# RWKV feature sums on TensorE: two products of rounded and remainder rows in place of one full-precision product

## The chip, the cores and the metric

The kernel runs on one core of a Trainium2 chip. The metric is the device time of one execution, in microseconds.

## The reference, cut to what matters

One layer of a hybrid decoder: RMSNorm, one input projection, four mixers (RG-LRU, gated MLP, RWKV-7, mLSTM), a gated merge, and a SwiGLU block, for 256 prompt tokens and 64 sample tokens (T = 320 columns). In the RWKV mixer, four things are sums over the 64 features of a head:

```python
kk = kk / jnp.maximum(jnp.linalg.norm(kk, axis=-1, keepdims=True), 1e-12)
...
o = _layernorm(o, ...)   # mean and variance over the head's features
o = o + jnp.sum(r * k * p['rwkv_rk'].astype(F32), axis=-1, keepdims=True) * v
```

## The kernel before, in words

Features lie on the 128 partitions, tokens along the columns, so an activation of 512 features is four tiles of 128 x 320. A sum over the features of a head is a matmul with `ones2`, a 128 x 128 matrix with two blocks of ones.

**The large matmuls** are split by hand into single-pass numbers. A weight piece (128 x 1024) arrives by DMA in `w_raw`, ACT rounds it to `w_hi` (L1871 and others), POOL subtracts to get the remainder `w_lo` (L1460), and PE runs three products for each of its eight tiles (L1489 to L1491): 24 matmuls a piece. The three buffers are rings of four pieces: ACT rounds piece p + 3 only when piece p - 1 has been used by PE. So ACT, POOL and PE are a pipeline that is at most three pieces deep.

**The front** is the input projection: 212 pieces, two for each of 106 output blocks. When a block's two pieces are done, DVE scales it into `ev` (L2049), ACT applies a sigmoid where the block is a gate (L1835) and sends it to DRAM.

**The mixers run inside the front.** The front's order is written out by hand in `mixers_pe`: `fill(name, n)` puts n pieces between two steps of a mixer and notes in `at[name]` how many pieces are done by then; PE then waits on the mixer's semaphore. The pieces are the cover under which DVE and ACT prepare the next step. On the other engines `upto(eng, name, back)`, `full` and `was_read` first do that engine's own front work up to `at[name] - back` (ACT: L1871 and L1835; DVE: L2049) and then go on with the mixer. Every engine works strictly in its program's order, so a mixer step that waits holds up the front work behind it.

**The RWKV part**, with the number of pieces done: `C_low` at 111, three more pieces, `C_kk` five later at 119, the four sums of squares (`single`, L399, called at L532), `C_rk` six later at 125, four sums of r k rk (L536), `C_scaled` 14 later, five chunks of the recurrence, then the sample states (`C_um`, one piece before each of four), `C_mean` after one piece, four sums of the output (L688), `C_var` after one piece, four sums of squares (L691), four gate products, then the last eight pieces.

On DVE (L1205 to L1229) the inputs k, r and v are mixed one after the other, five large operations each; kk squared is made after k (L1212). Then come the scans of the decay (L1215), the wait for the first sums and a chain of reciprocal and products (L1221 to L1229), at whose end is the semaphore `C_rk`. On ACT, the sigmoids of the low-rank products (L897), the roots of the first sums (L901), then two exponentials over 128 x 1280 (L904, L905), which wait only for the scans; every change between sigmoid, root and exponential loads a table. At the end of the chunks DVE copies the output into `c_t` (L1340), and builds the masked rows for the sample states (L1346), on which PE waits (`C_um`, L679).

Of the kernel before, what the change touches and what calls it, by code (L numbers as in the profile page):

```python
# [18 lines left out]
F32 = mybir.dt.float32  # L19
F32R = mybir.dt.float32r  # L20
# [76 lines left out]
def build(nc, a):  # L97
# [3 lines left out]
    with ctx:  # L101
        def S(name):

            if name not in sems:
                sems[name] = ctx.enter_context(nc.semaphore(name))
            return sems[name]

        def sb(name, shape, dt=F32, c=ctx):
            return c.enter_context(nc.sbuf_tensor(name, shape, dt))
# [20 lines left out]
        ssum2 = sb("ssum2", [P, T])  # L130
        small = sb("small", [P, NOUT])
# [246 lines left out]
        def mixers_pe(pe, pieces):  # L378
# [16 lines left out]

            def single(lhs, rhs, *key, parts=P):

                o = bank(*key)
                filled(pe.matmul(o[0:parts, 0:T], lhs, rhs, start=True, stop=True), *key)  # L399
# [130 lines left out]
            pe.wait_ge(S("C_kk_sq"), 1)  # L530
            for h in hs:
                single(K("ones2"), c_rk[:, h, :], "C_kk_sum", h)  # L532
            fill("C_rk", 6)
            pe.wait_ge(S("C_rk"), 1)
            for h in hs:
                single(K("ones2"), c_rk[:, h, :], "C_rk_sum", h)  # L536
# [148 lines left out]
            was_read(pe, "C_o", 4)  # L685
            for h in hs:
                single(K("ones2"), c_t[:, h, :], "C_mean", h)
            fill("C_var", 1)  # L688
            pe.wait_ge(S("C_osq"), 1)
            for h in hs:  # L690
                single(K("ones2"), c_k[:, h, :], "C_var", h)  # L691
# [109 lines left out]
        def mixers_act(act, front_split):  # L801
            sc = nc.scalar

            act.wait_ge(S("A_abs"), 1)
# [8 lines left out]
            act.wait_ge(S("A_soft"), 1)  # L813
# [38 lines left out]
            act.wait_ge(S("D_abs"), 1)  # L852
            sc.activation(d_rows[:, 4, :], d_rows[:, 3, :], ACT.Exp, scale=-1.0).then_inc(S("D_exp"), 1)
            upto(act, "D_rows", 1)
            act.wait_ge(S("D_bm"), 2)
            sc.activation(d_rows[:, 5, :], d_rows[:, 5, :], ACT.Exp, scale=-1.0).then_inc(S("D_ex"), 1)
            sc.activation(d_rows[:, 6, TP:T], d_rows[:, 6, TP:T], ACT.Exp).then_inc(S("D_ex"), 1)
            act.wait_ge(S("D_ex"), 2)
# [34 lines left out]
            upto(act, "C_low")  # L893
            for h in range(4):
                for what, dst, bias in ((0, c_w, "w0"), (1, c_a, "a0")):
                    full(act, "C_lora", what, h)
                    sc.activation(dst[:, h, :], M[2 * (h % 2) + what][:, 0:T], ACT.Sigmoid,  # L897
                                  bias=V(bias, h)).then_inc(read("C_lora", what, h), 1)
# [6 lines left out]
            sc.activation(c_t, c_t, ACT.Exp, scale=EXPM05).then_inc(S("C_decay"), 1)  # L905

# [13 lines left out]
        def mixers_dve(dve, link, sync):  # L920
# [47 lines left out]

            def halves(n0, src, count):
                for c in range(C4):  # L970
                    dve.wait_ge(S("y_hi_made"), count + c + 1)
                    tt(y_lo[:, n0 + c, :], src[:, c, :], y_hi[:, n0 + c, :].bitcast(F32), ALU.subtract).then_inc(S("y_lo_made"), 1)
# [6 lines left out]
            v.nop().then_inc(S("A_abs"), 1)  # L979
# [3 lines left out]
            put(ts(a_t[:, 4, :], a_t[:, 4, :], 4.0, None, ALU.mult), "A_soft", 1)  # L983
# [74 lines left out]
            def starts(row):  # L1058
# [4 lines left out]
            put(stt(r3, rf, -1.0, rf, ALU.mult, ALU.max), "D_abs", 1)  # L1063
            upto(dve, "D_rows", 8)
            dve.wait_ge(S("D_exp"), 1)
# [11 lines left out]
            put(tt(r5, r2, ri, ALU.add), "D_bm", 1)  # L1077
# [3 lines left out]
                   ri[:, TP:T].rearrange("p (b e) -> p b e", b=NS), ALU.subtract), "D_bm", 2)  # L1081
# [4 lines left out]
            dve.wait_ge(S("D_ex"), 2)  # L1086
# [118 lines left out]
            for x, z, name, back in ((1, c_k, "k", 4), (0, c_r, "r", 2), (2, c_v, "v", 0)):  # L1205
                upto(dve, "C_low", back)
                dve.wait_ge(S(f"C_{name}_in"), 16)
                mix_in(z, c_d, V(f"mu_{name}", 0, 4), c_sh[:, 4 * x:4 * x + 4, :], sh[:, 4 * x:4 * x + 4, :],
                       f"C_mixed_{name}")
                if x == 1:  # L1210
                    link(tt(c_kk, c_k, vb4("kk"), ALU.mult)); sync()
                    put(tt(c_rk, c_kk, c_kk, ALU.mult), "C_kk_sq", 1)  # L1212
            for h in range(4):
                was_read(dve, "C_lora", 0, h)
                v.tensor_tensor_scan(c_t[:, h, :], gate[:, 0, :], c_w[:, h, :], 0.0, ALU.mult,  # L1215
                                     ALU.add).then_inc(S("C_scan"), 1)
# [12 lines left out]
            put(tt(c_rk, c_rk, vb4("rk"), ALU.mult), "C_rk", 1)  # L1229
            upto(dve, "C_scaled", 6)  # L1230

            link(tt(c_a, c_kk, c_a, ALU.mult))
# [22 lines left out]
            for ch in range(5):  # L1255
# [78 lines left out]
                if not smp:  # L1334
                    link(copied(c_t[:, :, 64 * ch:64 * ch + 64], ("C_o", n), 0))
                    put(added(c_S, ("C_o", n), 1), *use("C_o", n))
                    sync()
                    put(tt(c_S, c_S, bc(c_wend[:, :, ch], 2, 64), ALU.mult), "C_S_ready", n + 2)
                else:
                    put(copied(c_t[:, :, 64 * ch:64 * ch + 64], ("C_o", n), 0), *use("C_o", n))  # L1340
                    for h in range(4):
                        if h:
                            full(dve, "C_Ss", h - 1)
                        for x, src in ((0, h_F), (1, h_vtok)):
                            um = c_um[:, x, :].rearrange("p (b e) -> p b e", b=NS)
# [128 lines left out]
        def _(pe):  # L1474
# [268 lines left out]
        def _(act):  # L1743
# [139 lines left out]
            front_act(at["end"])  # L1883
            store_blocks(at["end"] // 2)
            if at["end"] < NFRONT:
                front_turns(at["end"], (NFRONT - at["end"]) // 8, True)
# [108 lines left out]
        def _(dve):  # L1995
# [73 lines left out]
            front_dve(at["end"])  # L2069
            if at["end"] < NFRONT:  # L2070
                front_turns(at["end"], (NFRONT - at["end"]) // 8)
# [339 lines left out]
```

## Time and profile before

| | |
|---|---|
| time, median of 3 executions | 2117.19 us (2115.34 to 2118.4) |
| the profiled execution: its own time | 2118.08 us |
| its span, first to last instruction | 2116.3 us |
| busy: PE, POOL, ACT, DVE | 2067.0, 1443.5, 764.1, 712.9 us |
| mean granted TensorE clock | 0.99 |

Engines: PE is TensorE's matmuls, DVE is VectorE, ACT is ScalarE, POOL is GpSimd. In the timeline a row has its start, its length, the engine, the line, the operation, what it writes and reads, its shape and how many instructions are merged; square brackets say how long the engine had been idle and what ended that. A full-precision matmul shows as two instructions. Matmuls are pipelined, so the distance between starts, not the length, tells what one costs.

### The profile page before, as it was taken

The numbers are of one execution on the slowest core, as the hardware profiler recorded it, in microseconds if no ns is written. First come the engines' busy times: TensorE is split into PE (matmuls) and PEld (weight loads), VectorE is DVE, ScalarE is ACT, GpSimd is POOL, SyncE is SP. The second block draws the span as 40 slices with busy tenths as digits, with TensorE's granted clock in tenths as the row PEclk, the third lists the DMA queues.
The fourth block names the chain that finished last, engine by engine and source line by source line (L and its number), as shares of the span: only waits on it lengthen the run. The fifth ranks groups of instructions, "written<-read, shape, count | busy, mean of one in ns | idle before, by whom it ended". The sixth has DMA issues, their size and how long they took to land.

```text
span 2116.3 us, 39702 instructions
## 1 busy us (share of the span) xinstructions
PE 2067.0 (98%) x15831; PEld 2028.8 (96%) x15831; DVE 712.9 (34%) x1123; ACT 764.1 (36%) x938; POOL 1443.5 (68%) x1104
## 2 busy tenths in 40 slices
PE   7999999999999999999999999999999999999997
PEld 7999989988999999899999999999999999999997
DVE  5568445667432222637511711111000111111112
ACT  5254242434422222333333633333333333333332
POOL 6777755557764554579876677777777677777774
PEclk9999999999999999999999999999999999999999
DMA  7665645555544443468654454445555545454552
GB/s 246 193 184 183 202 139 174 186 169 150 164 148 122 131 129 117 119 224 265 200 201 151 122 151 147 149 148 151 149 145 155 150 144 151 145 157 139 151 153 99
DMA packets 123727, 338.90 MB, mean 160 GB/s; under 512 B 14932, under 2 KB 50628, under 8 KB 123240
## 3 DMA queue, kind: packets, MB, share of 16 engines
q1 hardware_dynamic: 106128, 315.40, 49.2%
q10 hardware_dynamic: 17496, 22.03, 2.9%
q8 instruction: 76, 1.25, 0.2%
q14 instruction: 27, 0.22, 0.0%
HBM read 313.50 MB, written 23.89 MB: 159 GB/s over the span
## 4 chain that ended last, share of the span: by engine, by line
PE 54%; POOL 24%; issue 21%; DVE 1%; POOLq 0%; ACT 0%; DVEq 0%
POOL w_lo L1460 24%; PE banks_g L1490 16%; PE banks_g L1489 16%; PE banks_g L1491 16%; PE banks_g L1596 1%; PE banks_m L1597 1%; PE banks_m L1596 1%; PE banks_g L1597 1%; PE banks_m L1598 1%; PE banks_g L1598 1%; PE banks_g L1622 1%; PE banks_g L1623 0%; PE banks_g L1626 0%; PE banks_m L1490 0%; PE banks_m L1489 0%
## 5 line engine op out<-in xcount | busy, mean ns | idle before, releaser
L1460 POOL TENSOR_TENSOR w_lo<-w_raw,w_hi 128x512 fp32r<-128x512 f32 (+1 forms) x1096 | 1437.2, 1337 | 651.5 <-ACT w_hi L1871 315.7
L1489 PE MATMUL banks_g<-x_hi,w_hi 128*128 128x320 f32 x3200 | 1005.6, 314 | 10.9 <-POOL w_lo L1460 7.8
L1490 PE MATMUL banks_g<-x_lo,w_hi 128*128 128x320 f32 x3200 | 993.0, 310 | 0.0
L1491 PE MATMUL banks_g<-x_hi,w_lo 128*128 128x320 f32 x3200 | 992.9, 310 | 0.0
L1489 PEld LDWEIGHTS banks_g<-x_hi,w_hi 128*128 128x128 f32 x3200 | 604.7, 189 | 19.4 <-issue 6.3
L1490 PEld LDWEIGHTS banks_g<-x_lo,w_hi 128*128 128x128 f32 x3200 | 604.7, 189 | 1.7 <-issue 0.2
L1491 PEld LDWEIGHTS banks_g<-x_hi,w_lo 128*128 128x128 f32 x3200 | 604.9, 189 | 0.0
L1871 ACT ACTIVATE w_hi<-w_raw 128x1024 fp32r<-128x1024 f32 x188 | 197.0, 1057 | 435.9 <-PE banks_g L1491 357.1
L1766 ACT ACTIVATE w_hi<-w_raw 128x1024 fp32r<-128x1024 f32 (+1 forms) x248 | 257.9, 1041 | 244.7 <-PE banks_g L1491 242.5
L1491 PE MATMUL banks_g<-a_hi,w_lo 128*128 128x320 f32 x704 | 217.4, 309 | 0.0
L1489 PE MATMUL banks_g<-a_hi,w_hi 128*128 128x320 f32 x704 | 217.4, 309 | 0.0
L1490 PE MATMUL banks_g<-a_lo,w_hi 128*128 128x320 f32 x704 | 217.4, 309 | 0.0
L2049 DVE TENSOR_TENSOR ev<-banks_g,rstd 128x320 f32<-128x320 f32 x106 | 51.1, 489 | 280.6 <-PE banks_g L1491 238.6
L1491 PEld LDWEIGHTS banks_g<-a_hi,w_lo 128*128 128x128 f32 x704 | 132.4, 188 | 0.0
L1489 PEld LDWEIGHTS banks_g<-a_hi,w_hi 128*128 128x128 f32 x704 | 132.4, 188 | 0.0
L1490 PEld LDWEIGHTS banks_g<-a_lo,w_hi 128*128 128x128 f32 x704 | 132.4, 188 | 0.0
L2183 DVE TENSOR_TENSOR term<-banks_g,rstd 128x320 f32<-128x320 f32 x40 | 19.7, 492 | 261.9 <-PE banks_g L1491 261.9
L2181 DVE TENSOR_TENSOR gate<-banks_g,rstd 128x320 f32<-128x320 f32 x40 | 19.7, 492 | 188.8 <-PE banks_g L1491 188.8
L1940 ACT ACTIVATE a_hi<-term 128x320 f32 (+1 forms) x44 | 20.7, 470 | 155.7 <-DVE term L2186 148.1
L1976 ACT ACTIVATE w_hi<-w_raw 128x1024 fp32r<-128x1024 f32 (+1 forms) x45 | 44.4, 988 | 89.6 <-PE banks_g L1491 89.6
L1933 ACT ACTIVATE gate<-gate 128x320 f32<-128x320 f32 x41 | 19.4, 473 | 121.3 <-DVE gate L2181 119.2
L1896 ACT ACTIVATE w_hi<-w_raw 128x1024 fp32r<-128x1024 f32 x32 | 34.0, 1061 | 69.1 <-PE banks_m L1598 28.6
(365 smaller groups left out, 1752.0 us busy)
## 6 DMA issues: line engine op xcount, KB each, us to landing
w_raw<-in_w_f SPq DMA_DIRECT2D x211, 512.0 KB, 4.0
w_raw<-in_w_fi SPq DMA_DIRECT2D x176, 512.0 KB, 3.7
w_raw<-in_w_fo SPq DMA_DIRECT2D x64, 512.0 KB, 3.5
front_scratch<-ev ACTq DMA_DIRECT2D x106, 160.0 KB, 2.5
w_raw<-in_w_br SPq DMA_DIRECT2D x32, 512.0 KB, 4.6
w_raw<-in_w_o SPq DMA_DIRECT2D x32, 512.0 KB, 3.7
arena<-front_scratch SPq DMA_DIRECT2D x25, 640.0 KB, 5.5
w_raw<-in_w_fo SPq DMA_DIRECT2D x32, 384.0 KB, 3.1
```

The source lines that it names most:

```text
L1460: low = nc.gpsimd.tensor_tensor(w_lo[:, q % RING, c0:c1], w_raw[:, q % RING, c0:c1], w_hi[:, q % RING, c0:c1].bitcast(F32), ALU.subtract)
L1489: pe.matmul(out, wh, hi[:, k0 + k, :], start=first and k == 0, stop=False)
L1490: pe.matmul(out, wh, lo[:, k0 + k, :], start=False, stop=False)
L1491: mm = pe.matmul(out, wl, hi[:, k0 + k, :], start=False, stop=last and k == tiles - 1)
L1596: pe.matmul(out, wh, y_hi[:, y, :], start=k == 0, stop=False)
L1597: pe.matmul(out, wh, y_lo[:, y, :], start=False, stop=False)
L1598: mm = pe.matmul(out, wl, y_hi[:, y, :], start=False, stop=k == 3)
L1766: nc.scalar.activation(w_hi[:, slot, 0:tiles * P], w_raw[:, slot, 0:tiles * P], ACT.Copy).then_inc(S("w_hi_made"), 1)
L1871: nc.scalar.activation(w_hi[:, q % RING, :], w_raw[:, q % RING, :], ACT.Copy).then_inc(S("w_hi_made"), 1)
L1896: nc.scalar.activation(w_hi[:, q % RING, :], w_raw[:, q % RING, :], ACT.Copy).then_inc(S("w_hi_made"), 1)
L1976: nc.scalar.activation(w_hi[:, p % RING, 0:n], w_raw[:, p % RING, 0:n], ACT.Copy).then_inc(S("w_hi_made"), 1)
L2049: v.tensor_tensor(ev[:, b, :], G[b][:, 0:T], rstd[:, :], ALU.mult).then_inc(S(f"evac{b}"), 1)
```

## The change

The four groups of sums become two products each: the rows are rounded into `y_hi[:, 8:12]` by ACT, the remainder goes to `y_lo[:, 8:12]` by DVE, and PE multiplies both with a rounded `ones2_r`. (These slots hold the RWKV output later and are free until then.) New semaphores `C_sum_hi` and `C_sum_lo` tie the three. The fill before `C_rk` is 7 instead of 6, that before `C_var` 2 instead of 1. DVE's product `c_a` comes ahead of the second remainder. After the mixers, `at["end"]` lies 8 pieces on, and the pieces that remain are written out, where before the rest beyond the next multiple of eight ran as a loop. Some semaphores of the RG-LRU and mLSTM mixers are merged under one name with higher counts, and nothing else changes there.

```diff
+        ones2_r = sb("ones2_r", [P, P], F32R)
...
+            def summed(h, *key):
+                o = bank(*key)
+                pe.matmul(o[:, 0:T], ones2_r[:, :], y_hi[:, 8 + h, :], start=True, stop=False)
+                filled(pe.matmul(o[:, 0:T], ones2_r[:, :], y_lo[:, 8 + h, :], start=False, stop=True), *key)
...
             fill("C_kk", 5)
-            pe.wait_ge(S("C_kk_sq"), 1)
+            pe.wait_ge(S("C_sum_lo"), 1)
             for h in hs:
-                single(K("ones2"), c_rk[:, h, :], "C_kk_sum", h)
-            fill("C_rk", 6)
-            pe.wait_ge(S("C_rk"), 1)
+                summed(h, "C_kk_sum", h)
+            fill("C_rk", 7)
+            pe.wait_ge(S("C_sum_lo"), 2)
             for h in hs:
-                single(K("ones2"), c_rk[:, h, :], "C_rk_sum", h)
+                summed(h, "C_rk_sum", h)
...
             fill("C_mean", 1)
-            was_read(pe, "C_o", 4)
+            pe.wait_ge(S("C_sum_lo"), 3)
             for h in hs:
-                single(K("ones2"), c_t[:, h, :], "C_mean", h)
-            fill("C_var", 1)
-            pe.wait_ge(S("C_osq"), 1)
+                summed(h, "C_mean", h)
+            fill("C_var", 2)
+            pe.wait_ge(S("C_sum_lo"), 4)
             for h in hs:
-                single(K("ones2"), c_k[:, h, :], "C_var", h)
+                summed(h, "C_var", h)
...
             upto(act, "C_low")
+            sc.activation(ones2_r[:, :], K("ones2"), ACT.Copy)
+            act.wait_ge(S("C_kk_sq"), 1)
+            sc.activation(y_hi[:, 8:12, :], c_rk, ACT.Copy).then_inc(S("C_sum_hi"), 1)
...
             sc.activation(c_t, c_t, ACT.Exp, scale=EXPM05).then_inc(S("C_decay"), 1)
+            upto(act, "C_rk")
+            act.wait_ge(S("C_rk"), 1)
+            sc.activation(y_hi[:, 8:12, :], c_rk, ACT.Copy).then_inc(S("C_sum_hi"), 1)
+            was_read(act, "C_o", 4)
+            sc.activation(y_hi[:, 8:12, :], c_t, ACT.Copy).then_inc(S("C_sum_hi"), 1)
+            for h in range(4):
+                full(act, "C_mean", h)
+            act.wait_ge(S("C_osq"), 1)
+            sc.activation(y_hi[:, 8:12, :], c_k, ACT.Copy).then_inc(S("C_sum_hi"), 1)
...
+            def low_half(src, n):
+                dve.wait_ge(S("C_sum_hi"), n)
+                tt(y_lo[:, 8:12, :], src, y_hi[:, 8:12, :].bitcast(F32), ALU.subtract).then_inc(S("C_sum_lo"), 1)
...
+            low_half(c_rk, 1)
             for h in range(4):
                 was_read(dve, "C_lora", 0, h)
...
             put(tt(c_rk, c_rk, vb4("rk"), ALU.mult), "C_rk", 1)
+            link(tt(c_a, c_kk, c_a, ALU.mult))
+            upto(dve, "C_rk", 1)
+            low_half(c_rk, 2)
             upto(dve, "C_scaled", 6)
-            link(tt(c_a, c_kk, c_a, ALU.mult))
...
                     put(copied(c_t[:, :, 64 * ch:64 * ch + 64], ("C_o", n), 0), *use("C_o", n))
+                    low_half(c_t, 3)
...
             put(tt(c_k, c_t, c_t, ALU.mult), "C_osq", 1)
+            low_half(c_k, 4)
...
-            at["end"] = pieces(END_MORE + (NFRONT - END_MORE - pieces(0)) % 8)
-            if at["end"] < NFRONT:
-                front_turns(at["end"], (NFRONT - at["end"]) // 8)
+            at["end"] = pieces(END_MORE)
+            at["turns"] = pieces((NFRONT - pieces(0)) % 8)
+            if at["turns"] < NFRONT:
+                front_turns(at["turns"], (NFRONT - at["turns"]) // 8)
```

## Rows read from the trace of the kernel before

**Rows 1.** Page, part 1: busy time, share and instructions of each engine.
```profile
PE 2067.0 (98%) x15831; PEld 2028.8 (96%) x15831; DVE 712.9 (34%) x1123; ACT 764.1 (36%) x938; POOL 1443.5 (68%) x1104
```

**Rows 2.** Waits of PE between 480 and 850: total, times, longest (us).
```profile
PE banks_g L1489 <- POOL w_lo L1460: 4.3, 1, 4.3
```

**Rows 3.** Timeline of PE, 536 to 556: start, us, line, operation, count.
```profile
540.74 0.31 PE L1489 MATMUL banks_g<-x_hi,w_hi 128*128 128x320 f32 x1
...
541.18 2.31 PE L399 MATMUL banks_m<-arena,con 128*128 128x320 f32 x8
...
543.77 0.30 PE L1489 MATMUL banks_g<-x_hi,w_hi 128*128 128x320 f32 x1
```

**Rows 4.** Timeline of PE, 860 to 880: the sums for mean and variance.
```profile
873.71 2.31 PE L399 MATMUL banks_m<-arena,con 128*128 128x320 f32 x8
875.86 2.32 PE L399 MATMUL banks_m<-arena 96*128 96x320 f32 x8
```

**Rows 5.** Timeline of DVE, 470 to 545.
```profile
498.54 2.47 DVE L1193 TENSOR_TENSOR arena<-arena 128x1280 f32<-128x1280 f32 x1
501.05 1.54 DVE L1215 TENSOR_TENSOR_SCAN arena<-gate,arena 128x320 f32<-128x320 f32 x2
502.51 0.86 DVE L2049 TENSOR_TENSOR ev<-banks_g,rstd 128x320 f32<-128x320 f32 x2
...
535.48 0.89 DVE L2049 TENSOR_TENSOR ev<-banks_g,rstd 128x320 f32<-128x320 f32 x2
...
537.80 1.49 DVE L1229 TENSOR_TENSOR arena<-arena,vec 128x1280 f32<-128x1280 f32 x1
```

**Rows 6.** Timeline of ACT, 470 to 545.
```profile
481.65 1.78 ACT L897 ACTIVATE arena<-banks_m,vec 128x320 f32<-128x320 f32 x4 [0.77 <-PE banks_m L526]
...
503.01 0.47 ACT L1835 ACTIVATE ev<-ev 128x320 f32<-128x320 f32 x1 [9.86 <-DVE ev L2049]
```

**Rows 7.** Timeline of POOL, 470 to 545.
```profile
506.69 12.54 POOL L1460 TENSOR_TENSOR w_lo<-w_raw,w_hi 128x512 fp32r<-128x512 f32 x10 [7.02 <-ACT w_hi L1871]
...
538.07 3.63 POOL L1460 TENSOR_TENSOR w_lo<-w_raw,w_hi 128x512 fp32r<-128x512 f32 x2 [7.03 <-ACT w_hi L1871]
```

**Rows 8.** Timeline of ACT, 536 to 556.
```profile
536.00 0.47 ACT L1835 ACTIVATE ev<-ev 128x320 f32<-128x320 f32 x1 [7.58 <-DVE ev L2049]
...
538.01 1.28 ACT L904 ACT_TABLE_LOAD   x1
...
540.48 1.26 ACT L905 ACTIVATE arena<-arena 128x1280 f32<-128x1280 f32 x1
...
542.70 1.28 ACT L1835 ACT_TABLE_LOAD   x1
...
547.75 1.06 ACT L1871 ACTIVATE w_hi<-w_raw 128x1024 fp32r<-128x1024 f32 x1 [0.46 <-ACT ev L1835]
```

**Rows 9.** Timeline of PE, 505 to 515: after the longest wait.
```profile
509.24 0.41 PE L1489 MATMUL banks_g<-x_hi,w_hi 128*128 128x320 f32 x1 [4.30 <-POOL w_lo L1460]
...
513.07 0.31 PE L1489 MATMUL banks_g<-x_hi,w_hi 128*128 128x320 f32 x1
```

**Rows 10.** Stretches: us, busy of PE, PEld, DVE, ACT, POOL, granted clock, DMA.
```profile
416.00:418.00 2.00, 0.87 (x6) 0.59 (x5) 0.90 (x2) 1.58 (x4) 2.00 (x2) 1.00 0.97 394
510.00:515.00 5.00, 5.00 (x27) 5.00 (x26) 0.41 (x1) 1.08 (x3) 4.96 (x5) 0.69 0.78 229
1163.00:1170.00 7.00, 4.73 (x21) 4.57 (x20) 6.18 (x14) 3.78 (x10) 2.48 (x2) 0.64 0.39 139
```

**Rows 11.** Timeline of DVE, 840 to 858: states of the samples.
```profile
844.06 0.43 DVE L1276 COPY arena<-banks_m 128x256 f32<-128x256 f32 x1
844.52 2.40 DVE L1346 TENSOR_TENSOR arena<-arena,con 128x512 f32<-128x512 f32 x2
...
856.67 1.28 DVE L1346 TENSOR_TENSOR arena<-arena,con 128x512 f32<-128x512 f32 x2
```

**Rows 12.** Timeline of PE, 840 to 850.
```profile
847.64 1.09 PE L679 MATMUL banks_m<-arena 32*64 32x256 f32 x16
```

More of the change, by code:

```diff
@@ L802, in mixers_act @@
             sc = nc.scalar
-            act.wait_ge(S("A_abs"), 1)
+            act.wait_ge(S("A_lambda"), 1)
             sc.activation(a_t[:, 1, :], a_t[:, 0, :], ACT.Exp, scale=-1.0).then_inc(S("A_exp"), 1)
@@ L811, in mixers_act @@
                 sc.activation(a_i[:, c, :], M[c][:, 0:T], ACT.Sigmoid, bias=V("bx", c)).then_inc(read("A_i", c), 1)
-            act.wait_ge(S("A_soft"), 1)
+            act.wait_ge(S("A_lambda"), 2)
             for c in range(C4):
@@ L851, in mixers_act @@
             upto(act, "D_rows", 8)
-            act.wait_ge(S("D_abs"), 1)
-            sc.activation(d_rows[:, 4, :], d_rows[:, 3, :], ACT.Exp, scale=-1.0).then_inc(S("D_exp"), 1)
+            act.wait_ge(S("D_gates"), 1)
+            sc.activation(d_rows[:, 4, :], d_rows[:, 3, :], ACT.Exp, scale=-1.0).then_inc(S("D_ex"), 1)
             upto(act, "D_rows", 1)
-            act.wait_ge(S("D_bm"), 2)
+            act.wait_ge(S("D_gates"), 3)
             sc.activation(d_rows[:, 5, :], d_rows[:, 5, :], ACT.Exp, scale=-1.0).then_inc(S("D_ex"), 1)
             sc.activation(d_rows[:, 6, TP:T], d_rows[:, 6, TP:T], ACT.Exp).then_inc(S("D_ex"), 1)
-            act.wait_ge(S("D_ex"), 2)
+            act.wait_ge(S("D_ex"), 3)
             act.dma_start(row_copy("M"), d_rows[:, 0, :]).then_inc(S("D_rows_out"), 16)
@@ L978, in mixers_dve @@
             link(stt(a_t[:, 0, :], V("lam", 0, 4), -1.0, V("lam", 0, 4), ALU.mult, ALU.max)); sync()
-            v.nop().then_inc(S("A_abs"), 1)
+            v.nop().then_inc(S("A_lambda"), 1)
             dve.wait_ge(S("A_exp"), 1)
@@ L982, in mixers_dve @@
             link(ts(a_t[:, 5, :], a_t[:, 4, :], -8.0, None, ALU.mult)); sync()
-            put(ts(a_t[:, 4, :], a_t[:, 4, :], 4.0, None, ALU.mult), "A_soft", 1)
+            put(ts(a_t[:, 4, :], a_t[:, 4, :], 4.0, None, ALU.mult), "A_lambda", 2)
             upto(dve, "A_conv", 5)
@@ L1062, in mixers_dve @@
             link(ts(rf, rf, V("bf", parts=4), None, ALU.add)); sync()
-            put(stt(r3, rf, -1.0, rf, ALU.mult, ALU.max), "D_abs", 1)
+            put(stt(r3, rf, -1.0, rf, ALU.mult, ALU.max), "D_gates", 1)
             upto(dve, "D_rows", 8)
-            dve.wait_ge(S("D_exp"), 1)
+            dve.wait_ge(S("D_ex"), 1)
             softplus_of(rf, r4, r2, r3, r5, r6, 1)
@@ L1076, in mixers_dve @@
             link(v.tensor_tensor_scan(ri, drop, r3, 0.0, ALU.add, ALU.max)); sync()
-            put(tt(r5, r2, ri, ALU.add), "D_bm", 1)
+            put(tt(r5, r2, ri, ALU.add), "D_gates", 2)
             link(v.tensor_copy(O("m", 4)[:, 0:1], r5[:, TP - 1:TP]))
@@ L1080, in mixers_dve @@
             put(tt(r6[:, TP:T].rearrange("p (b e) -> p b e", b=NS), bc(d_m0[:, 1:], 2, LS),
-                   ri[:, TP:T].rearrange("p (b e) -> p b e", b=NS), ALU.subtract), "D_bm", 2)
+                   ri[:, TP:T].rearrange("p (b e) -> p b e", b=NS), ALU.subtract), "D_gates", 3)
             link(v.tensor_copy(d_mend[:, 0:1], ri[:, TP - 1:TP]))
@@ L1085, in mixers_dve @@
             full(dve, "D_turned")
-            dve.wait_ge(S("D_ex"), 2)
+            dve.wait_ge(S("D_ex"), 3)
             link(v.tensor_copy(d_g[:, 0:8], M[0][:, 0:8]))
@@ L1882, in _ @@
             mixers_act(act, front_split)
[L1883 to L1886, printed above, removed]
+            front_act(at["turns"])
+            store_blocks(at["turns"] // 2)
+            if at["turns"] < NFRONT:
+                front_turns(at["turns"], (NFRONT - at["turns"]) // 8, True)
             def high_merged(n):
@@ L2068, in _ @@
             mixers_dve(dve, link, sync)
-            front_dve(at["end"])
-            if at["end"] < NFRONT:
-                front_turns(at["end"], (NFRONT - at["end"]) // 8)
+            front_dve(at["turns"])
+            if at["turns"] < NFRONT:
+                front_turns(at["turns"], (NFRONT - at["turns"]) // 8)
             def merged_low(n):
```

## The prediction

> **What bounds the kernel now.** Read first the busy shares: PE is busy for 98% of the span [rows 1]. PE, not POOL or DMA, is therefore what every microsecond is paid on, and the question for each edit is only whether it shortens PE's own work or makes PE wait. Read second PE's waits where the RWKV part lies: between 480 and 850 us one wait on the pipeline of weights is listed, 4.3 us for `w_lo` [rows 2], and none at a sum (L399). Today's fills cover all four sums. Read third, in the timelines of ACT and DVE, what ends the waits on the mixers' side, since the change puts its new steps there. At 503.01 ACT had been idle for 9.86 us for an `ev` of DVE [rows 6], because DVE was mixing v (last operation at 498.54) and running scans (501.05) before it came to its front work at 502.51 [rows 5]; `w_hi`, made by ACT, then frees POOL after 7.02 us [rows 7], and PE resumes at 509.24 [rows 9]. So the one wait is a chain DVE, ACT, POOL, PE, and the first new DVE step stands in it.
>
> **What PE saves.** Four full-precision sums run from 873.71 to 875.86, 2.15 us [rows 4]. A product of rounded numbers costs a third of the 0.44 us between L1489 at 540.74 and the next start at 541.18, three matmuls later [rows 3]: 0.147 us. Eight of them are 1.17 us, so each group saves 0.98 us and the four save **3.9 us**. The two fills that grow move pieces from the front's end and add none.
>
> By the Trainium skill ("TensorE: Matmul & The Clock Gate", section "Back-to-back issue gap") a warm product takes its columns over the clock plus 2.5 ns, which I estimate at 0.136 us here; the saving would be 4.2 us. The row's 0.147 us is what this kernel's own stream does, and I take that.
>
> **First sums (`C_kk`).** ACT's rounding of kk squared comes when ACT was idle for 0.77 us anyway [rows 6]; a Copy of 128 x 1280 I price at 1.26 us, as the exponential of that shape [rows 8]. What is left over delays one `w_hi` by under 1 us while POOL has earlier pieces queued: nothing. The remainder on DVE is a subtraction of 128 x 1280, 1.49 us at best and 2.47 us at worst [rows 5], and it is put between the mixing of v and the scans, that is into the chain above. No cover is left there, so the wait of 4.3 us grows by all of it; a gain is excluded, since DVE works in order. POOL is idle at that time [rows 7], so I take **+1.5 us** (ends 1.5 and 2.5). PE reaches the sums after that, without waiting.
>
> **Second sums (`C_rk`).** Here the change adds a round trip on ACT. Before, PE waited only on DVE's product, which starts at 537.80 and takes 1.49 us [rows 5], and PE came at 541.18 [rows 3]: covered by 1.9 us. After, PE comes one piece later (24 x 0.147 = 3.53 us) and one group sooner: 541.18 + 3.53 - 0.98 = 543.7. But ACT must first do all its front work up to piece 126. In the rows of before that list is, from 536.00 on: a sigmoid that waited for DVE, a rounding, a table and the two exponentials (538.01, 540.48), roundings, a table (542.70) and sigmoids, and it is done at 547.75 [rows 8]. The new program asks for the same list in another order: one rounding and one sigmoid come ahead of the exponentials. None of it goes, and its start still hangs on DVE's `ev` at 535.48 [rows 5]. The first sums end some 0.2 us sooner, so ACT is free at about 547.5. Then the copy (1.26) and the remainder (1.49) and three handovers of some 0.1 us: PE may start at 550.5. The wait is 550.5 - 543.7 = **6.8 us**, a part of it already at piece 125, whose `w_lo` comes from POOL at 538.07 + 3.63 = 541.7 [rows 7]. Ends: 6.2, if a DMA issue falls away, and 8.0, if the remainder takes 2.47. Queued behind ACT's wait are only later roundings, three pieces ahead; they are not late next. The product `c_a`, moved forward, fits before ACT is done.
>
> **The clock.** After the wait of 4.3 us PE needed 3.83 us (509.24 to 513.07) for 15 matmuls that cost 2.20 at full pace [rows 9], and the granted clock of 510 to 515 is 0.69, that is partly the lower of its levels of 1.2 and 2.4 GHz [rows 10]. The first sums' wait pays this already; the new one of 6.8 us should pay it once more: **+1.6 us** (ends 0 and 1.9).
>
> **Third sums (`C_mean`).** The sum itself has plenty of time. But the remainder stands on DVE between the copy of the output (844.06, 0.43 us) and the masks for the sample states (844.52, 2.40 us for both) on which PE waits [rows 11]. After the copy come ACT's rounding, 1.26, and the remainder, 1.49, with two handovers: the masks end 3.0 us later, at about 849.9, against PE's start at 847.64 [rows 12]. So PE waits **+2.3 us** (ends 1.1, if the masks take 1.28 as at 856.67 [rows 11], and 2.6). Whether the clock falls after it is open: it stayed at 1.00 around an idle time of 1.1 us and fell to 0.64 in a stretch with 2.3 us [rows 10], but there PE's work was sparse. I take 0, and 1.6 for the range.
>
> **Fourth sums (`C_var`) and the end.** Mean sums at about 868, DVE's four subtractions and square, then ACT 1.26 and DVE 1.49 to 2.47, end at 875.3 to 876.3; with the second piece PE comes at 876.3. I take 0 (0 to 0.5). ACT's roundings behind this wait are three pieces ahead. The last pieces written out instead of looped: 0, as DVE's closing chain keeps its distance from `C_gate`.
>
> **Sum.** -3.9 + 1.5 + 6.8 + 1.6 + 2.3 = +8.3 us on the profiled execution's 2118.1, hence 2126.4. The median of the runs shown is 2117.2, 0.9 lower, so I predict **2125.5 us**. The low ends of all terms give -3.9 + 1.5 + 6.2 + 0 + 1.1 = +4.9, the high ends -3.9 + 2.5 + 8.0 + 1.9 + 2.6 + 1.6 + 0.5 = +13.2: 2122 to 2130.
>
> **Rivals.**
> *The cover at `C_rk` holds.* If ACT's rounding starts by 543.7 - 1.26 - 1.49 = 540.9, PE doesn't wait there, and the sum is -3.9 + 1.5 + 2.3, about 0: 2117, no change. For it speaks that the fill was lengthened by a piece; against it, ACT's list, which ran until 547.75 [rows 8].
> *All new steps are hidden* but for the first: 2117.2 - 3.9 = 2113.3, or a little less where ACT's idle time hides more. This is faster, if only just. It needs DVE to have room at 501, and DVE's row there has none [rows 5].
> *POOL and DVE slow one another.* The rounding remainders on POOL took 12.54 / 10 = 1.25 us a half in one stretch and 3.63 / 2 = 1.8 in another where DVE worked [rows 7]. If each new remainder runs at 2.47, the terms of the first two sums grow by 1.0 each: 2127.5, slower.
> The Trainium skill ("GPSIMD Engine Reference", section "Specifications") says that POOL's way to SBUF is shared with VectorE and contended by operations with two SBUF inputs, which all four remainders are. The trace agrees in part: DVE's own row stayed at 1.49 while POOL's rose to 3.63.
> *The products aren't single-pass.* Two products at the old 0.54 us would add 8.6 instead of saving 3.9: 2138. The front's products of the same types speak against it.
>
> **How the numbers follow.** A measurement of this kernel tells about 0.2% (4.2 us) from no change. Slower by the main case 0.62, by contention 0.13, by products 0.02: **0.77**. No change, mainly the first rival: **0.17**. Faster: **0.06**. The range of the slower cases is 2122 to 2130; reaching into the first rival, I give 2118 to 2130.5.
>
> **What would show it.** In the changed profile: groups of sums of about 1.2 us; a wait of PE of 5 to 7 us on DVE's new subtraction ahead of the second group, with ACT busy or late just before; the wait for `w_lo` at 5.8 instead of 4.3; a wait of 2 us at the first L679; the clock below 1.00 after the first two. If PE shows no wait at the second group, ACT's list was shorter than I read it, and the forecast is wrong.

## The result, and the profile after

The changed kernel takes 2131.43 us (median of 4 executions, 2128.01 to 2133.89) against 2117.39 for the kernel before on the same chip: ratio 1.0069, 95% interval [1.0055, 1.0084], slower by some 14 us. The forecast was 2125.5, at most 2130.5: the direction was right, the size too small. The profiled execution has a span of 2127.4 us against 2116.3. Three executions far above all others of their kernels (2510.8, 4071.09 and 11454.03 us) are left out of every median and ratio here.

PE is as busy as before in the sum (part 1 of the page, after; it answers to [rows 1]):

```profile
PE 2066.3 (97%) x15831; PEld 2029.2 (95%) x15831; DVE 718.6 (34%) x1127; ACT 767.6 (36%) x943; POOL 1446.1 (68%) x1104
```

The time went into waits and a lower clock, between PE's first low-rank product of the RWKV part and the first product of the next pass. Answers of the trace on these two lines, before and then after (behind the three durations in ns stand the first and the last start, us):

```profile
L526 PE MATMUL banks_m<-arena x16: 427/428/532, 480.8 to 493.8; 32*128 32x320 f32 x16
...
L1596 PE MATMUL banks_g<-y_hi,w_hi x128: 307/310/412, 934.3 to 1040.4; 128*128 128x320 f32 x128
```

```profile
L533 PE MATMUL banks_m<-arena x16: 427/428/532, 479.7 to 492.7; 32*128 32x320 f32 x16
...
L1625 PE MATMUL banks_g<-y_hi,w_hi x128: 307/310/411, 946.7 to 1052.7; 128*128 128x320 f32 x128
```

Before, the stretch lasted 934.3 - 480.8 = 453.5 us; after, 946.7 - 479.7 = 467.0: **+13.5 us**, with the same products in it apart from the sums. That is more than the span's 11.1: ahead of the stretch the changed kernel was 1.1 us shorter, behind it 1.3, so the merged semaphores of the other mixers, which lie ahead of it, show no cost. In the second profiles of both kernels (g2 and a0 below) the stretch lasts 455.5 and 466.8 us, so the difference is 11.3 to 13.5 by which two are compared. PE's waits in this stretch (total, times, longest), before and after:

```profile
PE banks_g L1489 <- POOL w_lo L1460: 4.3, 1, 4.3
PE banks_m L569 <- issue: 2.5, 1, 2.5
PE banks_m L679 <- DVE arena L1346: 1.3, 2, 0.7
```

```profile
PE banks_g L1517 <- POOL w_lo L1488: 7.6, 2, 6.0
PE banks_m L686 <- DVE arena L1373: 4.2, 2, 3.5
PE banks_m L400 <- DVE y_lo L991: 3.9, 1, 3.9
PE banks_m L576 <- issue: 3.8, 2, 2.1
PE banks_m L406 <- ACT arena L928: 0.3, 1, 0.3
```

8.1 us of waits became 19.8, **+11.7**. The sums are cheaper: the first group's first and last product and the next start,

```profile
519.61 0.31 PE L400 MATMUL banks_m<-y_hi,ones_r 128*128 128x320 f32 x1
...
520.63 0.31 PE L401 MATMUL banks_m<-y_lo,ones_r 128*128 128x320 f32 x1
520.78 0.31 PE L1517 MATMUL banks_g<-x_hi,w_hi 128*128 128x320 f32 x1
```

take 520.78 - 519.61 = 1.17 us where a full-precision group took 2.15 [rows 4]: -0.98 each, **-3.9** for four at full clock. What is left is 13.5 - 11.7 + 3.9 = **5.7 us**. It goes with the clock. Stretches of both kernels (columns as in [rows 10]; the number ahead of the last two is the granted clock), before and after:

```profile
500.00:520.00 20.00, 15.70 (x91) 14.86 (x89) 5.86 (x9) 10.36 (x16) 12.50 (x10) 0.91 0.51 151
540.00:560.00 20.00, 20.00 (x132) 19.36 (x131) 0.98 (x2) 11.77 (x14) 18.11 (x15) 1.00 0.64 184
640.00:660.00 20.00, 17.54 (x302) 16.80 (x302) 7.02 (x15) 4.05 (x6) 8.41 (x7) 0.91 0.32 98
845.00:870.00 25.00, 23.65 (x188) 20.07 (x186) 18.36 (x21) 6.37 (x8) 14.71 (x11) 1.00 0.40 119
```

```profile
500.00:520.00 20.00, 14.03 (x78) 13.77 (x77) 6.23 (x9) 9.20 (x13) 12.49 (x10) 0.83 0.46 145
540.00:560.00 20.00, 14.49 (x82) 13.97 (x81) 5.06 (x5) 10.83 (x12) 14.95 (x11) 0.83 0.49 149
640.00:660.00 20.00, 17.90 (x322) 16.66 (x322) 6.15 (x14) 4.95 (x6) 11.34 (x9) 1.00 0.42 130
845.00:870.00 25.00, 21.49 (x275) 19.54 (x274) 9.17 (x11) 4.69 (x5) 9.41 (x7) 0.86 0.30 92
```

A stretch's length times what its clock lacks to 1.00 bounds what the 1.2 GHz level took: before 1.8 + 0 + 1.8 + 0 = 3.6 us, after 3.4 + 3.4 + 0 + 3.5 = 10.3, so at most 6.7 more; less of it was lost, since PE idled in a part of these stretches. Elsewhere between 480 and 940 us both profiles have 1.00.

The largest new wait, that of the r k sums, in the timelines of ACT, DVE and PE (after): ACT comes to the copy (L918) only behind its table loads, exponentials and roundings, and DVE's remainder (L991) only behind that.

```profile
540.41 1.28 ACT L914 ACT_TABLE_LOAD   x1 [0.39 <-ACT ev L1864]
...
547.35 0.47 ACT L1864 ACTIVATE ev<-ev 128x320 f32<-128x320 f32 x1
...
548.22 1.27 ACT L918 ACTIVATE y_hi<-arena 128x1280 fp32r<-128x1280 f32 x1 [0.40 <-ACT ev L1864]
```

```profile
549.52 1.77 DVE L991 TENSOR_TENSOR y_lo<-arena,y_hi 128x1280 fp32r<-128x1280 f32 x1 [6.60 <-ACT y_hi L918]
```

```profile
543.71 0.41 PE L1517 MATMUL banks_g<-x_hi,w_hi 128*128 128x320 f32 x1 [1.65 <-POOL w_lo L1488]
...
551.35 0.64 PE L400 MATMUL banks_m<-y_hi,ones_r 128*128 128x320 f32 x1 [3.86 <-DVE y_lo L991]
```

### The profile page after: what moved, and what is told of

It is laid out like the page before. It is cut to its first block, busy times and chain, and to the rows that moved or that the text cites. A ratio compares the mean times of both kernels' runs of the same rounds, so it can differ in the third digit from the quotient of the medians.

```text
span 2127.4 us, 39710 instructions
## 1 busy us (share of the span) xinstructions
PE 2066.3 (97%) x15831; PEld 2029.2 (95%) x15831; DVE 718.6 (34%) x1127; ACT 767.6 (36%) x943; POOL 1446.1 (68%) x1104
## 3 DMA queue, kind: packets, MB, share of 16 engines
q8 instruction: 76, 1.25, 0.2%
## 4 chain that ended last, share of the span: by engine, by line
PE 54%; POOL 24%; issue 21%; DVE 1%; POOLq 0%; ACT 0%; DVEq 0%
POOL w_lo L1488 24%; PE banks_g L1517 16%; PE banks_g L1518 16%; PE banks_g L1519 16%; PE banks_g L1625 1%; PE banks_m L1625 1%; PE banks_g L1626 1%; PE banks_m L1626 1%; PE banks_g L1627 1%; PE banks_m L1627 1%; PE banks_g L1651 0%; PE banks_g L1652 0%; PE banks_g L1655 0%; PE banks_m L1517 0%; PE banks_m L1518 0%
## 5 line engine op out<-in xcount | busy, mean ns | idle before, releaser
L1517 PE MATMUL banks_g<-x_hi,w_hi 128*128 128x320 f32 x3200 | 1006.3, 314 | 14.6 <-POOL w_lo L1488 11.2
L1900 ACT ACTIVATE w_hi<-w_raw 128x1024 fp32r<-128x1024 f32 x196 | 205.2, 1057 | 442.7 <-PE banks_g L1519 366.1
L1795 ACT ACTIVATE w_hi<-w_raw 128x1024 fp32r<-128x1024 f32 (+1 forms) x240 | 249.6, 1040 | 239.5 <-PE banks_g L1519 239.3
L2005 ACT ACTIVATE w_hi<-w_raw 128x1024 fp32r<-128x1024 f32 (+1 forms) x45 | 44.4, 988 | 89.6 <-PE banks_g L1519 89.6
L1925 ACT ACTIVATE w_hi<-w_raw 128x1024 fp32r<-128x1024 f32 x32 | 33.9, 1061 | 69.0 <-PE banks_m L1627 28.3
```

The costliest lines, as they stand in the source:

```text
L1517: pe.matmul(out, wh, hi[:, k0 + k, :], start=first and k == 0, stop=False)
L1795: nc.scalar.activation(w_hi[:, slot, 0:tiles * P], w_raw[:, slot, 0:tiles * P], ACT.Copy).then_inc(S("w_hi_made"), 1)
L1900: nc.scalar.activation(w_hi[:, q % RING, :], w_raw[:, q % RING, :], ACT.Copy).then_inc(S("w_hi_made"), 1)
L1925: nc.scalar.activation(w_hi[:, q % RING, :], w_raw[:, q % RING, :], ACT.Copy).then_inc(S("w_hi_made"), 1)
L2005: nc.scalar.activation(w_hi[:, p % RING, 0:n], w_raw[:, p % RING, 0:n], ACT.Copy).then_inc(S("w_hi_made"), 1)
```

## The experiments

The theory: the four round trips through ACT and DVE cost time by where they stand in those engines' orders, by PE's waits and the half clock behind them; the split products save what they should. The main rival: the added copies and remainders cost it wherever they stand. Each ratio is to the kernel before timed beside that run, so runs are compared by their ratios. A second one came up on the way: the moved front pieces.

**The r k copy ahead of the exponentials** (e1)

```diff
+            act.wait_ge(S("C_rk"), 1)
+            sc.activation(y_hi[:, 8:12, :], c_rk, ACT.Copy).then_inc(S("C_sum_hi"), 1)
             act.wait_ge(S("C_scan"), 4)
...
-            upto(act, "C_rk")
-            act.wait_ge(S("C_rk"), 1)
-            sc.activation(y_hi[:, 8:12, :], c_rk, ACT.Copy).then_inc(S("C_sum_hi"), 1)
```

> Edit: in the changed kernel ScalarE makes the second rounded copy (of the products r*k) ahead of the two exponentials instead of behind them; nothing is added or left out. Theory (what costs is where the four round trips stand, and the half clock after each wait): the copy then starts near 540.4 us instead of 548.2, its remainder ends near 544.5, so TensorE's 3.9 us wait for the remainder (L400) goes, the 1.6 us wait for w_lo at the piece before stays, and about 3 us of half-clock loss behind it shrinks to 0 to 1.7: the kernel comes to 2131.4 - 3.9 - 1.3 to 3 = 2124.5 to 2126.2 us. Rival (the added copies and remainders themselves, and their contention with POOL, cost the time wherever they stand): 2130 to 2132 us.

Measured: 2126.01 us, ratio 1.0044 [1.0031, 1.0058], about 5 us less than the changed kernel. The copy now ends before the table load, and the stretch that had a clock of 0.83 has 1.00 (ACT's timeline, then the stretch):

```profile
541.92 1.27 ACT L914 ACTIVATE y_hi<-arena 128x1280 fp32r<-128x1280 f32 x1 [0.40 <-ACT ev L1863]
543.22 1.28 ACT L916 ACT_TABLE_LOAD   x1
```

```profile
540.00:560.00 20.00, 18.35 (x126) 18.09 (x125) 7.43 (x6) 13.70 (x15) 19.67 (x13) 1.00 0.53 150
```

The wait at L400 is gone from the list of waits, the others are the same within 0.5 us. All products, copies and remainders are still there: this part of the cost was order alone, and the half clock at 550 us came with the wait.

**The third remainder behind the first head's masks** (e3)

```diff
+            upto(act, ("C_Y", 4))
             was_read(act, "C_o", 4)
...
-                    low_half(c_t, 3)
...
+                        if h == 0:
+                            low_half(c_t, 3)
                         full(dve, "C_Ss", h)
```

> Edit: in the changed kernel the third remainder goes behind the masks of the first head's state products, and ScalarE does one more piece's rounding before it waits for the last chunk; nothing is added or left out. Theory: TensorE's two waits at L686 (3.5 and 0.7 us) come back to the 0.7 and 0.6 us of the kernel before, and the two half-clock stretches beside them (about 1.7 us each) go: 2131.4 - 2.9 - 3.4 = 2125.1 us (2124.5 to 2128.5 if one of the half-clock stretches stays). Rival (the remainder costs its 1.5 us wherever it stands): 2130 us or more, and the wait moves to the state sums of the first head (L1378 late, then L686 of the second head).

Measured: 2129.12, ratio 1.0066 [1.0052, 1.008]: hardly anything. The waits at L686 fell to 2.4 us (1.7 and 0.7), not to 1.3, and the clock in 845 to 870 stayed at 0.86. ACT's rounding did not come forward: ACT still idled 11.52 us ahead of its copy, so its two late roundings and POOL's remainders of them came together as before, now beside the second pair of masks, on which PE waited: the first pair took 1.29 us while POOL was idle, the second 3.46 beside it. The edit missed one of its two aims.

**The first remainder between the scans** (e4)

```diff
-            low_half(c_rk, 1)
             for h in range(4):
+                if h == 2:
+                    upto(dve, ("C_lora", 0, 2))
+                    low_half(c_rk, 1)
                 was_read(dve, "C_lora", 0, h)
```

> Edit: in the changed kernel the first remainder goes from ahead of the scans to between the second and third scan, where VectorE waits for ScalarE's sigmoids; nothing is added or left out. Theory: ScalarE's roundings from 503.3 us on come 1.5 us earlier, so TensorE's first wait for w_lo (L1517 on L1488) is 4.3 to 4.6 us instead of 6.0 and the half clock behind it lasts 3.4 us instead of 6.8: 2131.4 - 1.5 - 1.1 to 1.7 = 2128.2 to 2128.8 us. Rival (no gain: VectorE's time is not what this wait hangs on): 2131 us with the wait still at 6.

Measured: 2129.45, ratio 1.0062 [1.0049, 1.0076]; the first wait is 4.6 us instead of 6.0, the clock in 500 to 520 is 0.91 instead of 0.83. As expected by the trace; in the time, 1.5 us lies inside the interval.

**All three moves** (e5): the three edits above together.

> Edit: the three moves together; every copy, remainder and product of the changed kernel is still there. Theory: what is left is the saving of the products, 3.9 us, plus the 1.6 us wait for w_lo ahead of the r*k sums and what clock it costs: 2131.4 - 6.5 (r*k, 5.3 to 6.9) - 6.3 (state sums) - 2.8 (first wait) = 2115.8 us, range 2113.5 to 2121; below the kernel before (2117.4) or level with it. Rival (the added work itself costs): 2128 us or more. Second rival (only the round trip of the r*k sums matters): 2124.5 to 2126, as the move of that copy alone.

Measured: 2118.96, ratio 1.0019 [1.001, 1.0028]: 10.6 us of the 14.6 come back with every added operation still in place. The main rival, 2128 us or more, is out. But 4 us stay where the theory had none. PE's waits in the same stretch:

```profile
PE banks_g L1520 <- POOL w_lo L1491: 6.2, 2, 4.6
PE banks_m L576 <- issue: 4.0, 2, 2.5
PE banks_m L686 <- DVE arena L1374: 2.4, 2, 1.7
PE banks_m L406 <- ACT arena L928: 0.3, 1, 0.3
```

Against before that is 1.6 (w_lo ahead of the r k sums), 1.5 (a second wait for issue), 1.1 (L686), 0.3 and 0.3 more, 4.8 in all: the 3.9 of the products is spent on it. The stretch lasts 456.2 us, 2.7 more than before and 0.7 more than in g2.

**Four kernels beside one another.** The changed kernel unaltered (a0):

> The changed kernel unaltered, timed beside the next three so that they can be compared on one chip: 1.0069 times the kernel before, as before, 2129 to 2132 us.

Measured: 2131.99, ratio 1.0074 [1.0061, 1.0088], with the same waits and half-clock stretches at the same places.

The three moves with full-precision products, in all four groups (f1):

```diff
-                summed(h, "C_kk_sum", h)
+                single(K("ones2"), c_rk[:, h, :], "C_kk_sum", h)
...
```

> Edit: the kernel with the three moves, but its 16 sums are again taken as one product in full precision each; every copy, remainder and wait stays, the remainders are only waited for and not read by TensorE. Theory (the products save their 3.9 us, and the work added on ScalarE and VectorE costs little of its own): 3.9 us above the kernel with the three moves, 2121.5 to 2124 us. Rival (split products are no faster in place, the time lies elsewhere): within 1 us of it.

Measured: 2122.07, ratio 1.0023 [1.0013, 1.0033]; the span is 2121.3 against 2116.9, but the ratios differ by 0.0004 only, some 1 us, with intervals of 2 us each. By the time it is inconclusive: the executions' spread is as large as the effect. The traces say more. The stretch lasts 458.2 us against 456.2, though f1's waits are 0.2 us shorter and its clock in 640 to 660 is 1.00 where e5 has 0.91, at most 1.8 us: 2.0 + 0.2 + 1.8 = 4.0, about the 3.9 of the products.

The three moves, and an eviction of DVE inside the chain ahead of r k (f2):

```diff
+            upto(dve, "C_rk", 5)
             link(stt(c_rk, c_a, -1.0, vb4("ka"), ALU.add, ALU.mult)); sync()
```

> Edit: the kernel with the three moves, and VectorE makes the eviction of one earlier block inside the chain ahead of the r*k products rather than together with the next one; nothing is added. Theory: ScalarE's rounding of two pieces then starts about 3 us earlier (531 instead of 534 us), GpSimd's remainder of the weights too, and TensorE's 1.6 us wait for w_lo one piece ahead of the r*k sums goes: 1.6 us below the kernel with the three moves, 2115.5 to 2118 us. Rival (that wait is bound by GpSimd's rate or by the transfers of the weights): no change.

Measured: 2119.42, ratio 1.0016 [1.0006, 1.0026]: no gain. The wait for w_lo ahead of the sums went, but PE then came 1.6 us sooner and waited 1.1 us for the second remainder (L400). The wait only changed its name.

Two of the three moves, without that of the third remainder (f3):

> Edit: of the three moves only those of the r*k copy and of the first remainder; the third remainder stands as in the changed kernel. Theory by the single moves (5.2 and 1.5 us on record, the third 0.6): 2123 to 2125 us, and the move of the third remainder is worth 1 to 2 us only, since it left 2.4 us of the 4.2 us wait at L686. Rival (the third move is worth its full 5 us when the other two are made): 2122 us or less cannot be reached without it, 2124 to 2126 us here and the waits at L686 at 4.2 us.

Measured: 2123.24, ratio 1.0031 [1.0019, 1.0043]; against e5 that is 0.0012 more, some 2.5 us for the third move, which the two intervals (2.5 and 1.9 us) don't part from nothing; the waits at L686 are 4.2 us here.

**The moved pieces alone** (g1): the kernel before, with

```diff
-            fill("C_rk", 6)
+            fill("C_rk", 7)
...
-            fill("C_var", 1)
+            fill("C_var", 2)
```

> Edit: the kernel before, with only the change's moves of front pieces: seven instead of six ahead of the r*k sums, two instead of one ahead of the variance sums; sums in full precision, no copies, no remainders. Theory (the moved pieces cost nothing of their own, the waits and the half clock behind them do): within 1.5 us of the kernel before, 2115 to 2118 us. Rival (the shift of every later piece by one, which puts the sparse products and the state sums beside other roundings and evictions, costs the 3 to 4 us that are left over in the kernel with the three moves): 2119 to 2121 us.

Measured: 2126.77, ratio 1.0049 [1.0036, 1.0062]. This edit left out the change's other half, the end of the front: with two pieces moved forward, the old count puts the copies for the next pass behind more pieces, and the pass starts with a wait that neither kernel has.

```profile
938.05 0.63 PE L1596 MATMUL banks_g<-y_hi,w_hi 128*128 128x320 f32 x1 [4.38 <-DVE y_lo L972]
```

With `at["end"]` and `at["turns"]` as in the change (h1):

> Edit: the kernel before with the change's moves of front pieces (seven ahead of the r*k sums, two ahead of the variance sums) and now also its edit of the end of the front, so that two pieces stand ahead of the last copies again; sums in full precision, no copies, no remainders. Theory: the 4.4 us wait at the start of the next pass that the moves alone had brought goes; left are 0.6 us for w_lo one piece ahead of the r*k sums and a second wait of about 1.5 us in the chunks: 0 to 2.5 us above the kernel before, 2116 to 2119.5 us. Rival (the moved pieces cost 4 us or more of their own): 2121 us or more.

Measured: 2121.59, ratio 1.0016 [1.0007, 1.0024]: some 3 us. The pieces that I had costed at nothing cost about as much as the products save. In its trace stand 0.4 us for w_lo ahead of the r k sums and two waits for issue (4.2 us) where the kernel before has one (2.5, in g2 1.6). The clock is lower too, though the first wait is the 4.3 us of before:

```profile
PE banks_g L1489 <- POOL w_lo L1460: 4.7, 2, 4.3
PE banks_m L569 <- issue: 4.2, 2, 2.7
```

```profile
500.00:520.00 20.00, 15.70 (x91) 15.28 (x91) 6.79 (x9) 9.21 (x13) 12.96 (x11) 0.83 0.52 146
840.00:860.00 20.00, 20.00 (x265) 18.72 (x264) 5.09 (x8) 3.53 (x4) 8.35 (x7) 0.83 0.27 75
```

**A second profile of the kernel before** (g2)

> The kernel before unaltered, for a second profile of it: which half-clock stretches between 440 and 900 us belong to it in every execution. On record are three, at 469, 510 and 650 us. Theory: the one behind the first wait for w_lo (510) comes again, none stands at 550 or from 840 to 870, where the changed kernel has them in both of its profiles. Rival (they fall by chance): stretches at 550 or 840 to 870 here too.

Measured: 2115.98, ratio 1.0003 [0.9992, 1.0013]. Two of its stretches:

```profile
540.00:560.00 20.00, 20.00 (x139) 20.00 (x138) 1.47 (x3) 8.39 (x10) 18.19 (x15) 1.00 0.72 213
825.00:845.00 20.00, 20.00 (x280) 19.18 (x276) 4.59 (x7) 3.46 (x4) 8.08 (x6) 0.83 0.23 71
```

The clock is 0.91 in 500 to 520 again and 1.00 in 540 to 560, but 0.83 in 825 to 845. So the half-clock stretch at 510 us belongs to the kernel before too, the one at 550 stands in the changed one and not in this one, but one around the sparse products before the sample states comes without the change. All 18 profiles of this case but the first of the kernel before have one between 820 and 860 us.

**Further moves** (g3): e5 and f2's eviction, with `if h == 3` instead of `h == 0`, and ACT's next rounding ahead of its wait:

```diff
+            upto(act, ("C_o", 4))
+            front_split(at[("C_um", 0)])
             was_read(act, "C_o", 4)
```

> Edit: the kernel with the three moves and the earlier eviction, with the third remainder behind the masks of the last head instead of the first, and ScalarE's next rounding really ahead of its wait for the last chunk. Theory: the waits at L686 come to 1.3 us instead of 2.4 and one half-clock stretch of two beside them goes: 1 to 3 us below the kernel with three moves, 2116 to 2118.5 us. Rival (no gain, because GpSimd's remainders of the weights then lie beside the first masks): 2119 us or more.

Measured: 2118.98, ratio 1.0006 [0.9997, 1.0015]; waits at L686 1.0 us. Level with the kernel before.

**Three groups only** (g4): the r k sums as before (`single`, fill 6, no second copy or remainder), the other moves as in g3 and e4.

> Edit: split products for three of the four groups of sums only (sums of squares, mean, variance); the r*k sums stay one product in full precision behind six pieces as in the kernel before, with no second copy and no second remainder; first remainder between the scans, the next one behind the masks of the last head. Theory: no wait ahead of the r*k sums, waits at L686 near 1.3 us, first wait 4.3 to 4.6: 2.9 us of products saved and nothing lost, 2112.5 to 2115 us, faster than the kernel before by 0.1 to 0.2 per cent. Rival (the added work itself costs 3 to 4 us): 2116 to 2118 us.

Measured: 2115.87, ratio 0.9993 [0.9984, 1.0002]: 1 to 1.5 us less, which is inside the interval. It has one wait for issue (1.9), 1.3 at L686, 4.6 for w_lo.

**The eviction inside the mixing of v.** The first wait for w_lo stands in all of these kernels, because DVE evicts nothing from 490 to 502 us. One line moves an eviction into that gap:

```diff
                 link(tt(seq_starts(d), state, seq_starts(z), ALU.subtract)); sync()
+                if name == "C_mixed_v":
+                    upto(dve, "C_decays")
                 link(tt(d, d, bc(mu, 2, T), ALU.mult)); sync()
```

With three split groups (h2):

> Edit: the kernel with three split groups, and VectorE makes one eviction inside the mixing of v instead of after it, so that ScalarE's roundings no longer wait some 10 us for it; nothing is added. Theory: the first wait for w_lo (4.6 us on L1489's counterpart) goes or shrinks below 1.5 us and the half-clock stretch behind it with it: 4 to 6 us below the kernel with three split groups, 2110.5 to 2113 us, faster than the kernel before by 0.2 to 0.3 per cent. Rival (GpSimd's rate sets that wait, not the eviction): 2115 to 2117.5 us, wait still over 3.

Measured: 2108.26, ratio 0.9948 [0.9935, 0.9961]: 11 us faster than the kernel before. In the kernel before (h3):

> Edit: the kernel before with the same single eviction inside the mixing of v, sums in full precision. Theory: the same 4 to 6 us, 2111 to 2113.5 us; with three split groups 2 to 3 us are gained on top of it, so this one is 1 to 3 us slower than that. Rival: no change, 2115.5 to 2118 us.

Measured: 2110.25, ratio 0.9966 [0.9954, 0.9978]. With all four groups (h4):

> Edit: the kernel with all four groups split and all moves made (third remainder behind the last head's masks), with the same eviction inside the mixing of v. Theory: 4 to 6 us below the kernel without it (2119.0 on record), 2113 to 2115 us, and 1.5 to 3.5 us above the three-group version, because the r*k sums still cost a wait and the moved pieces one more wait in the chunks. Rival (split groups are worth their 0.98 us each once the waits are gone): level with or below the three-group version.

Measured: 2115.36, ratio 0.9986 [0.9977, 0.9994]; PE waits 2.6 us at L400. ACT's timeline in h2, its waits, and its stretch:

```profile
495.45 0.47 ACT L1867 ACTIVATE ev<-ev 128x320 f32<-128x320 f32 x1 [3.31 <-DVE ev L2081]
```

```profile
PE banks_m L576 <- issue: 2.2, 1, 2.2
PE banks_m L686 <- DVE arena L1374: 1.3, 2, 0.7
PE banks_g L1628 <- POOL w_lo L1491: 0.6, 1, 0.6
PE banks_m L406 <- ACT arena L927: 0.4, 1, 0.4
```

```profile
500.00:520.00 20.00, 20.00 (x137) 19.84 (x136) 15.44 (x10) 11.33 (x16) 19.81 (x13) 1.00 0.58 180
```

ACT's sigmoid comes at 495.45 instead of 503.01 [rows 6], the wait of 4.3 us [rows 2] and the half clock behind it are gone (1.00 instead of 0.91), and the kernel gained more than the wait: 0.0034 x 2118 = 7 us in h3 for 4.3 us of wait. The split of three groups adds 0.0018 to it, 3.8 us, against 2.9 expected; the two intervals allow some 0 to 7. The two profiled executions have it the other way round, 448.4 us in h2's stretch against 446.2 in h3's, since h2's clock was below 1.00 for longer.

**One sum.** From the stretch of a profile subtract its waits and the bound on what its clock took (in stretches of 20 us, as above), and add 0.98 us for each split group (us):

| | stretch | waits | clock | split groups | left |
|---|---|---|---|---|---|
| before | 453.5 | 8.1 | 3.6 | 0 | 441.8 |
| before again (g2) | 455.5 | 7.2 | 7.0 | 0 | 441.3 |
| changed | 467.0 | 19.8 | 10.3 | 3.9 | 440.8 |
| all three moves (e5) | 456.2 | 12.9 | 5.4 | 3.9 | 441.8 |
| the same, full products (f1) | 458.2 | 12.7 | 3.6 | 0 | 441.9 |
| pieces moved only (h1) | 459.4 | 10.2 | 8.6 | 0 | 440.6 |
| three groups, eviction (h2) | 448.4 | 3.9 | 5.2 | 2.9 | 442.2 |
| before, eviction (h3) | 446.2 | 2.8 | 1.8 | 0 | 441.6 |

What is left agrees within 1.6 us, where the stretches differ by 21; the other ten profiles leave 440 to 443. (A wait for w_lo among the next pass's products, 0.6 us in h2's list, lies behind the stretch and isn't counted.) So the split products do save their 3.9, and to within these 1.6 us the added copies and remainders cost PE nothing beyond the waits and the clock.

## Why the prediction was wrong, and where it was right

**What PE saves** held: 0.98 us a group, in the rows above. By the Trainium skill ("TensorE: Matmul & The Clock Gate", section "Back-to-back issue gap") eight products would be 1.09 us by my estimate, with a formula that the page gives for a product by itself and not for a stream with weight loads; the trace, which is of such a stream, has 1.17.

**First sums**: +1.5 foretold, 6.0 - 4.3 = +1.7 measured, by the chain that was named; in e4's trace 0.3 of it is left.

**Second sums**: 6.8 foretold, 1.65 + 3.86 = 5.5 measured; e1 took the second part away. ACT's list ran as read off, up to the sigmoid at 547.35; PE came later than the 543.7 that I had worked out: without its two waits it would have been there at 551.35 - 5.5 = 545.8. The working had left the first wait's own +1.5, and the clock behind it, out of PE's time.

**Third sums**: +2.3 foretold, 4.2 - 1.3 = +2.9 measured. DVE's remainder and masks after:

```profile
859.18 1.49 DVE L991 TENSOR_TENSOR y_lo<-arena,y_hi 128x1280 fp32r<-128x1280 f32 x1 [1.41 <-ACT y_hi L920]
860.58 3.44 DVE L1373 TENSOR_TENSOR arena<-arena,con 128x512 f32<-128x512 f32 x2
```

The masks took 3.44 us, not 2.40 [rows 11]: ACT's copy waits for the last chunk, and ACT's roundings, held up behind it, then came together and POOL's work with them. I had named what is queued behind ACT's wait only at the second and fourth sums.

**Fourth sums**: 0 foretold, no wait at L400 there. 0.3 us at the gate products is new.

**Moved pieces** were put at nothing, because they "move pieces from the front's end and add none". None is added, but the move costs: alone 1.0016 [1.0007, 1.0024] (h1), some 3 us, which are 1.7 us more wait for issue, 0.4 for w_lo, and the clock. In the changed kernel the wait for issue grew by 1.3.

**The clock** is the step that put the time out of range. It was counted once, 1.6 us, on the ground that "the first sums' wait pays this already", and at 0 for the third sums, which was left open. It measured 5.7 us against the first profile of the kernel before, and against the second, by the same sum (467.0 - 455.5 - 12.6 + 3.9), 2.8. Three half-clock stretches go with waits. Behind the first wait the clock in 500 to 520 is 0.83 in all four profiles with a wait of 6.0 us, and 0.91 in nine of the eleven with 4.3 to 4.6; the other two are f3 and h1, so the longer wait is not the only thing that lengthens it. The one in 540 to 560 (0.83, in e4 0.91) stands in all four profiles in which PE waits 3.9 us at L400, and in none where it waits there 1.1 us or nothing; in h4, with 2.6 us, it is 0.93. The one in 860 to 880 (0.91) stands in all five with 4.2 us of waits at L686, and in one of the other thirteen. The fourth, between 820 and 860, is no cost of the change, as g2 shows; that the first profile of the kernel before lacks it accounts for the difference between 5.7 and 2.8.

The range was also missed by the executions: the profiled one took 2129.2 us, 2.8 above the 2126.4 that the sum gave for it, but the median lies 2.2 above the profiled one, where I had put it 0.9 below. The executions at 2133.65 and 2133.89 us had a mean granted clock of 0.985, those at 2128.01 and 2129.2 one of 0.987. Over all executions of a0 and of the kernel before beside it, the mean granted clock was 0.9853 against 0.9891, that is at most 0.0038 x 2117 = 8 us.

**The sum.** Waits 1.7 + 5.5 + 2.9 + 0.3, products -3.9: 6.5 us, where the same terms of the forecast gave 6.7. So these waits were sized rightly as a whole, in part by luck: the second was 1.3 too long, the other three 1.1 too short. With 1.3 for issue and 5.7 for the clock it is the 13.5.

**The rivals.** That the cover at `C_rk` holds, and that all steps but the first are hidden, is refuted by L400's 3.9 us. That POOL and DVE slow one another was right in part: the second remainder took 1.77, the masks 3.44. That the products aren't single-pass is refuted by the rows.

Still open: what PE waits for at "issue", and what brings the half-clock stretch between 820 and 860, ahead of which no wait is listed in the changed kernel.

## What to carry to other kernels

A cheaper product that needs a round trip through two other engines is worth its saving only where those engines come to it in time: write out their order around the new step, and put the step ahead of what nobody waits for (here exponentials and table loads). Count a lower clock behind every long new wait, not once, and count a piece moved from one place to another as a change at both ends. And look at the wait that was there already: one eviction moved into a gap of DVE gave 7 us, where all four splits were to save 3.9.

## What was not expected

- The time of one and the same kernel goes with the clock that it was granted: 20 executions of the kernel before, timed beside a0, lay between 2110.9 us (mean clock 0.993) and 2120.4 (0.986), about 1.3 us for each 0.001.
- A wait for "issue" at L569 (L576 after) among the small products of the chunks, 2.5 us once before, appears twice (3.4 to 4.5 us in all) in every kernel with seven pieces ahead of the r k sums, and once (1.5 to 2.5) in every kernel with six.
- DVE and POOL slow each other. Two scans took 1.54 us while POOL was idle [rows 5], but 3.58 in h2, beside POOL's remainders, which took 12.70 / 7 = 1.81 us a half there instead of 1.25 [rows 7]:

```profile
500.05 3.58 DVE L1243 TENSOR_TENSOR_SCAN arena<-gate,arena 128x320 f32<-128x320 f32 x2
```

```profile
499.42 12.70 POOL L1491 TENSOR_TENSOR w_lo<-w_raw,w_hi 128x512 fp32r<-128x512 f32 x7 [0.76 <-ACT w_hi L1903]
```

The Trainium skill ("GPSIMD Engine Reference", section "Specifications") says that the two engines contend where VectorE has two SBUF inputs, as a scan has; these rows agree, and show that both lose.
